# A hybrid retention / HGRN2 decoder layer on eight cores: x tiles ahead of the cosine tables, one logarithm and scan in each step, gamma's power folded into the query's rotary table

## The chip, the cores and the metric

The kernel runs on all 8 NeuronCores of one Trainium2 chip; each core does its own share of the tokens with the same program, and nothing is exchanged between cores. The metric is the device time in microseconds (us) of the slowest core; the time before is the median of 3 runs.

## The reference, cut to what matters

One decoder layer: RMSNorm, one input projection into eight column blocks, two recurrent mixers (retention and HGRN2), an output projection, an MLP, a final norm.

```python
proj = h @ w_in                       # 1024 -> 8 blocks of 512: rq rk rv rg hq hf hi hg
rq = rotary(rq, pos)                  # 4 heads of 128
rk = rotary(rk, pos) * 128 ** -0.5
log_gamma = log(1 - 2 ** (-5 - arange(4)))
o_r, s_ret = chunk_gla(rq, rk, rv, log_gamma, s_ret)
o_r = head_rmsnorm(o_r, ret_norm_w) * silu(rg)       # eps 1e-6
f = lb + (1 - lb) * sigmoid(hf)
o_h, s_hg = chunk_gla(silu(hq) * 128 ** -0.5, 1 - f, hi, log(f), s_hg)
o_h = head_rmsnorm(o_h, hgrn_norm_w) * silu(hg)
x = x + concat(o_r, o_h) @ w_out
x = x + square(relu(rmsnorm(x) @ w_up)) @ w_down
y = rmsnorm(x)
```

`chunk_gla` is S_t = diag(g_t) S_{t-1} + k_t^T v_t, o_t = q_t S_t in chunks; for HGRN2 it needs the running sum of log f inside a chunk, its exponential and the exponential of its negative.

## The kernel before, in words

Each core has 17 tiles of 128 tokens: 16 of the prompt, and tile 16 with the sampled sequences. The program has three stretches. In the first the eight blocks of w_in are loaded in float32, scaled and cast to bfloat16 (`cast_win`, on DVE and ACT), while tiles 0 and 1 are projected. The second is the mixer: steps s = 2 to 16. Step s projects for tile s (and, by pairs of tiles, for s + 1) and runs the recurrences of tile j = s - 2. The third is the output projection and the MLP in six blocks of two or three tiles.

There is no scheduler. Each engine's program is written out by hand, each engine works through its own list in order, and counting semaphores tie the lists together (`v_rotk` counts the rotated key tiles, `a_ln` the logarithms, and so on; `v_`, `a_`, `g_`, `p_`, `d_` say who counts: DVE, ACT, POOL, PE, a DMA). A wait at the head of a list holds all that stands behind it on that engine. This holds for SP too, whose list is only DMA issues.

In one step PE does eight projections into a ring of three PSUM banks (L746 with 256 columns, L756 with 512), and between them the small products: transposes of the rotated q and k (L775, L777), of the decayed k (L785), scores (L793, L801), state updates and outputs. A bank is taken again three projections later, so a projection waits for whoever reads its bank: ACT for silu and tanh, DVE for the rotary products (`rotary`, L1251 and L1252) and the values. The first projection of step s + 1 takes the bank of rk of step s, so it waits for DVE's second `rotary` call of step s. `sums_hg` (L857), ahead of the last projection of a step, waits for `rstd_ret`'s logarithm on ACT (L1623), as both sums use one PSUM bank.

The names that the change touches:

- `log_f` (L1585, ACT), `scan` (L1271, DVE) and `exp_f` (L1594, L1595, L1597, ACT): log f, its running sum, and the exponentials. `kt_qt` (L1280, L1285, DVE) multiplies with them. In an even step both tiles of a pair go through log and scan; the second tile's scan stands behind `rotary(s, 1)`, its `exp_f` at the end of ACT's step. An odd step has none of them.
- `rotated_q`, `rotated_k` (L619, L620, POOL): each adds the rotary products of DVE into bfloat16 q or k.
- The decay within a tile: k is scaled through the values with gamma^-(t+1) (`gtab`), and q is not scaled at all. The output is then off by a factor gamma^-(t+1) in each token. The norm takes that factor out, provided that eps carries it too: `epsr` holds 128 * eps * gamma^-2(t+1), and a second product (L851) adds it to the sums of squares (L850).
- SP: `load_x_mixer(i)` waits for `v_h` (tile i - 2 normed), `load_cs(p)`, the cosine and sine tables of tiles 2p and 2p + 1, waits for `v_rotk` (tile 2p - 3 rotated).
- POOL also issues the DMAs that stage the MLP's weights as bfloat16 in HBM (`stage`), two in each step.

```python
for i in range(5, NT):
    load_x_mixer(i)
    if i % 2 == 0:
        load_cs(i // 2)
```

## Time and profile before

| | |
|---|---|
| median of 3 runs | 919.97 us (918.01 to 921.19) |
| profiled execution, its own time | 921.37 us |
| span of its slowest core (core 6) | 919.8 us |
| spans of all 8 cores | 916.0 to 919.8 us |
| busy in the span: PE, DVE, ACT, POOL | 93%, 47%, 48%, 32% |
| chain that ended last: PE, DMA, ACT, issue, DVE, POOL | 74%, 11%, 5%, 4%, 3%, 1% |
| DMA queues, share of 16 engines: SP's, POOL's | 55.8%, 17.8% |

The span runs from a core's first to its last instruction; the time of the run has some 1.6 us around it. Matmuls overlap one another, so that PE's busy share says that PE seldom stands still, not that it works at its peak. All rows below are of core 6.

### The profile page before, as it was taken

What the parts mean: (1) busy time and instruction counts of PE and PEld (TensorE: products, weight loads), DVE (VectorE), ACT (ScalarE), POOL (GpSimd) and SP (SyncE); (2) the same over time, 40 slices, a digit from 0 to 9 for tenths busy, and PEclk for the clock granted to TensorE, in tenths of its full rate; (3) what the DMA queues carried; (4) which work ended last, traced back from release to release, by engine and by line L of the source; (5) the groups of instructions that cost most, each with busy time, mean ns of one, the idle gap of its engine ahead of it and who ended that gap; (6) DMA issues with size and microseconds to landing.
All of it is one profiled execution on the core that took longest, in us unless ns stands there. A gap on an engine that the chain in (4) does not pass through costs nothing.

```text
span 919.8 us, 18142 instructions; the slowest of 8 cores (916.0 to 919.8 us)
## 1 busy us (share of the span) xinstructions
PE 856.5 (93%) x5907; PEld 520.2 (57%) x5986; DVE 434.0 (47%) x657; ACT 444.0 (48%) x818; POOL 295.9 (32%) x313
## 2 busy tenths in 40 slices
PE   2569999999998999799999999999999999999997
PEld 2336776667666774664456545654465445644763
DVE  3655776776677767421245132532266215721512
ACT  4656877878787765531236222641254115411421
POOL 2202655565445544331015300540045103610220
PEclk9979999999999999999999999999999999999999
DMA  8990699999997019666657984699459965894793
GB/s 254 330 311 24 71 139 122 133 140 116 144 120 113 2 45 314 216 224 230 234 183 235 313 276 183 227 288 310 183 162 322 286 239 183 263 309 151 245 305 148
DMA packets 36990, 186.04 MB, mean 202 GB/s; under 512 B 4514, under 2 KB 6818, under 8 KB 22436
## 3 DMA queue, kind: packets, MB, share of 16 engines
q1 hardware_dynamic: 32020, 166.01, 55.8%
q0 software_dynamic: 4880, 18.88, 17.8%
q8 instruction: 51, 0.84, 0.4%
q14 instruction: 39, 0.32, 0.1%
HBM read 185.92 MB, written 36.70 MB: 242 GB/s over the span
## 4 chain that ended last, share of the span: by engine, by line
PE 74%; DMA 11%; ACT 5%; issue 4%; DVE 3%; POOL 1%; SPq 0%; DVEq 0%; ACTq 0%; POOLq 0%
PE ps L1045 25%; PE ps L1093 22%; PE ps L746 8%; DMA xt<-x 7%; PE ps L941 5%; PE ps L756 4%; DMA wf<-w_in 4%; PE ps L1067 2%; PE ps L960 1%; ACT win L1552 1%; PE ps L916 1%; POOL Sr L636 1%; PE ps L752 1%; PE ps L1012 1%; DVE rt L1251 1%
## 5 line engine op out<-in xcount | busy, mean ns | idle before, releaser
L1045 PE MATMUL ps<-h2T,wring 128*128 128x384 bf16 (+1 forms) x1488 | 233.7, 317 | 0.8
L1093 PE MATMUL ps<-wring,aT 128*128 128x512 bf16 x935 | 210.4, 379 | 1.3
L717 POOL TENSOR_TENSOR aT<-rl 128x384 bf16<-128x384 f32 (+1 forms) x96 | 83.2, 867 | 363.6 <-ACT rl L1788 363.2
L1045 PEld LDWEIGHTS ps<-h2T,wring 128*128 128x128 bf16 x1488 | 144.2, 98 | 81.5
L1788 ACT ACTIVATE rl<-ps 128x384 f32<-128x384 f32 (+1 forms) x192 | 89.4, 472 | 143.3 <-PE ps L1045 138.5
L1093 PEld LDWEIGHTS ps<-wring,aT 128*128 128x128 bf16 x960 | 93.5, 98 | 110.2
L756 PE MATMUL ps<-win,ogT 128*128 128x512 bf16 x525 | 125.1, 383 | 20.9 <-ACT win L1552 13.6
L746 PE MATMUL ps<-ogT,win 128*128 128x256 bf16 x1024 | 126.6, 280 | 9.6 <-ACT vph L1604 3.0
L746 PEld LDWEIGHTS ps<-ogT,win 128*128 128x128 bf16 x1024 | 99.9, 100 | 29.1 <-issue 13.9
L1420 DVE TENSOR_TENSOR aT<-rl 128x384 bf16<-128x384 f32 (+1 forms) x96 | 61.3, 641 | 111.9 <-ACT rl L1788 111.0
L756 PEld LDWEIGHTS ps<-win,ogT 128*128 128x128 bf16 x544 | 51.3, 98 | 68.4 <-issue 17.5
L1397 DVE TENSOR_TENSOR Xb<-Xb,ps 128x512 f32<-128x512 f32 x34 | 21.8, 683 | 104.5 <-PE ps L941 104.5
L1770 ACT ACTIVATE h<-Xb 128x1024 bf16<-128x1024 f32 x17 | 17.9, 1056 | 99.0 <-DVE Xb L1397 99.0
L1429 DVE TENSOR_TENSOR Xb<-Xb,ps 128x512 f32<-128x512 f32 x32 | 20.6, 684 | 92.8 <-PE ps L1093 70.5
L1779 ACT ACTIVATE h2T<-ps 128x1024 bf16<-128x1024 bf16 x17 | 17.4, 1022 | 74.7 <-PE ps L960 74.7
L941 PE MATMUL ps<-wout,ogT 128*128 128x512 bf16 x223 | 50.6, 379 | 0.1
L619 POOL TENSOR_TENSOR qrot<-rt,rt 128x256 bf16<-128x256 f32 x17 | 14.1, 829 | 89.8 <-DVE rt L1252 89.8
L636 POOL TENSOR_TENSOR Sr<-Sr,gtab 128x512 f32<-128x512 f32 x16 | 16.6, 1039 | 81.4 <-DVE Sr L1215 81.4
L641 POOL TENSOR_TENSOR Sh<-Sh,lastP 128x512 f32<-128x512 f32 x32 | 33.5, 1045 | 18.6 <-DVE Sh L1223 18.6
L1407 DVE SCALAR_TENSOR_TENSOR h<-Xb,ss,nffn 128x1024 bf16<-128x1024 f32 x17 | 22.2, 1306 | 33.0 <-ACT ss L1531 33.0
L941 PEld LDWEIGHTS ps<-wout,ogT 128*128 128x128 bf16 x224 | 21.7, 98 | 25.3
L1223 DVE TENSOR_TENSOR Sh<-Sh,ps 128x512 f32<-128x512 f32 x32 | 21.7, 678 | 14.9 <-PE ps L832 14.9
(176 smaller groups left out, 1144.2 us busy)
## 6 DMA issues: line engine op xcount, KB each, us to landing
wring<-wu_s SPq DMA_DIRECT2D x48, 1024.0 KB, 6.0
wring<-wd_s SPq DMA_DIRECT2D x48, 1024.0 KB, 10.7
wf<-w_in SPq DMA_DIRECT2D x16, 1024.0 KB, 12.3
xt<-x SPq DMA_DIRECT2D x17, 512.0 KB, 19.6
Xb<-x SPq DMA_DIRECT2D x17, 512.0 KB, 11.1
wu_s<-w_up POOLq DMA_DIRECT2D x8, 1024.0 KB, 25.9
wd_s<-w_down POOLq DMA_DIRECT2D x8, 1024.0 KB, 50.0
y<-Xb SPq DMA_DIRECT2D x16, 512.0 KB, 11.2
```

Of the source, the lines that this page charges most:

```text
L636: g.tensor_tensor(out=Sr, in0=Sr, in1=bc_last(gtab[:, 0, 1, :], 128), op=ALU.mult).then_inc(g_Sr, 1)
L641: g.tensor_tensor(out=Sh, in0=Sh, in1=last.broadcast_to([128, 4, 128]), op=ALU.mult).then_inc(g_Sh, 1)
L717: g.tensor_tensor(out=aT[:, f, 0:n], in0=rl[m % 4][:, 0:n], in1=rl[m % 4][:, 0:n], op=ALU.mult).then_inc(g_aT, 1)
L746: mm = pe.matmul(ps[bank][:, 256 * k:256 * k + 256].rearrange("p (i t) -> p i t", i=2), lhsT=win[n][:, kc, h * 128:(h + 1) * 128], rhs=hT[ ...
L756: mm = pe.matmul(ps[bank], lhsT=hT[:, i, kc, :], rhs=win[n][:, kc, :], start=kc == 0, stop=kc == 7)
L941: mm = pe.matmul(ps[bank], lhsT=ogT[:, i, mc, :], rhs=wout[:, mc, half * 512:(half + 1) * 512], start=mc == 0, stop=mc == 7)
L1045: mm = pe.matmul(ps[bank][:, 0:n], lhsT=wup[w % NR][:, kc, (f % 4) * 128:(f % 4 + 1) * 128], rhs=h2T[:, kc, 0:n], start=kc == 0, stop=kc == 7)
L1093: mm = pe.matmul(ps[2 * l + half], lhsT=aT[:, 4 * q + f, l * 128:(l + 1) * 128], rhs=wdn[w % NR][:, f, half * 512:(half + 1) * 512], start ...
L1397: op = v.tensor_tensor(out=xh, in0=xh, in1=ps[OP_BANKS[l][half] if b == 0 else 6 + half], op=ALU.add)
L1407: v.scalar_tensor_tensor(out=h2[t % 2], in0=Xb[b % 2][:, l, :], scalar=ss2[:, t % 2, :], in1=nffn, op0=ALU.mult, op1=ALU.mult).then_inc(v_ ...
L1420: v.tensor_tensor(out=aT[:, f, 0:n], in0=rl[m % 4][:, 0:n], in1=rl[m % 4][:, 0:n], op=ALU.mult).then_inc(v_aT, 1)
L1788: a.activation(out=rl[m % 4][:, 0:n], in_=ps[up_bank(b, f)][:, 0:n], func=AF.Relu).then_inc(a_rl, 1)
```

## The change

Three edits in the mixer.

1. SP's queue: the tables of tiles 2p, 2p + 1 are issued behind the x tile 2p + 2, not 2p. `gtab` is loaded right behind the first tables, the constants no longer wait for POOL's memsets, and `epsr` is gone.
2. Every step does `log_f(s)`, `scan(s)` and `exp_f(s)` of its own tile.
3. gamma^(t+1) goes into q: POOL multiplies the table of the coming tile with it (`decayed_cs` into `qtab`, behind `normed_hg`), and `rotary(s, 0)` on DVE multiplies with `qtab`. Its operand order is (head, half, 64) over a table by head; the size of the product, 128x512, is as before. L851 falls away, and the plain eps comes in as the bias of ACT's logarithm.

```diff
             load_cs(0)
+            load_consts(((gtab, gtab_d),), d_gt)
...
-            load_consts(((gtab, gtab_d),), d_gt)
...
-            sp.wait_ge(g_pad, 3)
-            load_consts(((nwT, nwT_d), (masks, masks_d), (epsr[0:2], epsr_d), (rowm, rowm_d)), d_cst)
+            load_consts(((nwT, nwT_d), (masks, masks_d), (rowm, rowm_d)), d_cst)
...
                 load_x_mixer(i)
-                if i % 2 == 0:
-                    load_cs(i // 2)
+                if i % 2 == 0 and i >= 8:
+                    load_cs(i // 2 - 1)
+            load_cs(8)
...
+            def decayed_cs(i):
+
+                if i == 0:
+                    g.wait_ge(d_gt, 16)
+                g.wait_ge(d_cs[i // 2 % 2], 16 * (i // 4 + 1))
+                if i >= 1:
+                    g.wait_ge(v_rotq, i)
+                tab = cs[i // 2 % 2][:, :, i % 2, :].unsqueeze(2).broadcast_to([128, 2, 4, 64])
+                pw = gtab[:, 0 if i < 16 else 1, 2, :].unsqueeze(1).unsqueeze(3).broadcast_to([128, 2, 4, 64])
+                g.tensor_tensor(out=qtab, in0=tab, in1=pw, op=ALU.mult).then_inc(g_qtab, 1)
...
+            decayed_cs(0)
             rotated_q(0)
+            decayed_cs(1)
             rotated_q(1)
             rotated_k(0)
             rotated_k(1)
-            g.wait_ge(d_gt, 16)
+            decayed_cs(2)
...
                 normed_hg(j)
+                if s + 1 < NT:
+                    decayed_cs(s + 1)
                 stage(2 * j)
...
-                pe.matmul(ps[T1], lhsT=ones, rhs=sqr, start=True, stop=False)
-                pe.matmul(ps[T1], lhsT=ones, rhs=epsr[:, 0 if j < 16 else 1, :],
-                          start=False, stop=True).then_inc(p_ssr, 1)
+                pe.matmul(ps[T1], lhsT=ones, rhs=sqr, start=True, stop=True).then_inc(p_ssr, 1)
...
+                if cb == 0:
+
+                    v.wait_ge(g_qtab, i + 1)
+                    pv = ps[bank].rearrange("p (h two d) -> p h two d", h=4, two=2)
+                    for k in range(2):
+                        op = v.tensor_tensor(out=rt[k].rearrange("p (h two) d -> p h two d", two=2), in0=pv,
+                                             in1=qtab[:, k].unsqueeze(2).broadcast_to([128, 4, 2, 64]), op=ALU.mult)
+                    op.then_inc(v_rotq, 1)
+                    return
...
-                if first_half:
-                    scan(s)
-                    rotary(s, 0)
-                    kt_qt(s)
-                    rotary(s, 1)
-                    if s < 16:
-                        scan(s + 1)
-                else:
-                    kt_qt(s)
-                    rotary(s, 0)
-                    rotary(s, 1)
+                scan(s)
+                rotary(s, 0)
+                kt_qt(s)
+                rotary(s, 1)
...
-                if s % 2 == 0:
-                    log_f(s)
+                log_f(s)
                 cast_hg(j, 0)
-                if s % 2 == 0 and s < 16:
-                    log_f(s + 1)
                 if 2 < s < NT - 2:
                     copy_hT(s + 2)
-                if s % 2 == 0:
-                    exp_f(s)
+                exp_f(s)
...
                 rstd_hg(j)
-                if s % 2 == 0 and s < 16:
-                    exp_f(s + 1)
```

ACT in step 3, the first odd step, before: `Sbh` and `Sbr` are the states cast for PE, `ogT` is the copy of a transposed x tile, `sqh` the squares, `rsr` the first norm's logarithm.

```order
L1638 ACTIVATE Sbr<-Sr 128x512
L1647 ACTIVATE Sbh_108<-Sh 128x512
L1545 ACTIVATE ogT<-ps 128x1024
L1616 ACTIVATE sqh<-ps 128x512
L1623 ACTIVATE rsr<-ps 128x512
```

The same place now:

```order
L1650 ACTIVATE Sbr<-Sr 128x512
L1597 ACTIVATE B_1_115<-B_1_95 128x512
L1659 ACTIVATE Sbh_108<-Sh 128x512
L1557 ACTIVATE ogT<-ps 128x1024
L1606 ACTIVATE lastP_121<-B_1_101 128x8
L1607 ACTIVATE B_1_115<-B_1_101 128x512
L1609 ACTIVATE B_1_101<-B_1_101 128x512
L1628 ACTIVATE sqh<-ps 128x512
L1635 ACTIVATE rsr<-ps,epst 128x512
```

The logarithm and the three exponentials of tile 3 now stand between PE's scores and the norm's logarithm that PE waits for. They stood in step 2 before, the logarithm in the middle of ACT's step and the exponentials at its end.

SP's queue from x tile 5 on, before (`xt_91` and `xt_90` are the two x buffers):

```order
L432 DMA xt_91<-x 128x1024
L432 DMA xt_90<-x 128x1024
L445 DMA cs_105<-cs 128x256
L432 DMA xt_91<-x 128x1024
L432 DMA xt_90<-x 128x1024
L445 DMA cs_104<-cs 128x256
```

And now:

```order
L432 DMA xt_91<-x 128x1024
L432 DMA xt_90<-x 128x1024
L432 DMA xt_91<-x 128x1024
L432 DMA xt_90<-x 128x1024
L445 DMA cs_105<-cs 128x256
L432 DMA xt_91<-x 128x1024
```

x tiles 7 and 8 are issued ahead of the tables of tiles 6 and 7; each later pair stands in the same order.

POOL at the end of a step, now: the product of the next table stands between the norm and the staging DMAs.

```order
L652 TENSOR_TENSOR Sh<-Sh,lastP_120 128x512
L664 TENSOR_TENSOR ogT<-t1h,rsh 128x512
L631 TENSOR_TENSOR qtab<-cs_105,gtab 128x512
L608 DMA wu_s<-w_up 256x2048 x2
L647 TENSOR_TENSOR Sr<-Sr,gtab 128x512
```

The third row is the one added; the others stood there in this order.

## Rows read from the trace of the kernel before

**Rows 1.** Steps 7, 8, 15: length; PE, PEld, DVE, ACT, POOL busy; clock, DMA share, GB/s.

```profile
168.38:186.50 18.12, 17.85 (x160) 12.85 (x159) 13.05 (x21) 15.19 (x27) 11.05 (x13) 1.00 1.01 118
186.50:205.32 18.82, 17.73 (x159) 12.70 (x159) 13.56 (x22) 13.05 (x22) 10.13 (x11) 1.00 1.00 141
319.81:337.19 17.38, 17.27 (x167) 12.60 (x167) 11.29 (x19) 12.77 (x20) 9.03 (x11) 1.00 0.01 2
```

**Rows 2.** PE in order of time; L775 marks each step, brackets are idle time ahead.

```profile
94.50 0.39 PE L775 MATMUL ps<-ident,qrot 128*128 128x128 bf16 x4
...
201.56 1.89 PE L756 MATMUL ps<-win,ogT 128*128 128x512 bf16 x8 [0.91 <-ACT rsr L1623]
203.58 1.91 PE L746 MATMUL ps<-ogT,win 128*128 128x256 bf16 x16
...
319.81 0.39 PE L775 MATMUL ps<-ident,qrot 128*128 128x128 bf16 x4
```

**Rows 3.** A wait of PE between 100 and 345 us: total, times, longest.

```profile
PE ps L756 <- ACT rsr L1623: 5.5, 6, 1.0
```

**Rows 4.** ACT in step 8, from the last silu to the exponentials.

```profile
193.39 0.60 ACT L1566 ACTIVATE B<-ps 128x512 f32<-128x512 f32 x1 [1.60 <-PE ps L746]
...
197.35 0.62 ACT L1585 ACTIVATE B<-B 128x512 f32<-128x512 f32 x1
197.87 1.01 ACT L1545 ACTIVATE ogT<-ps 128x1024 bf16<-128x1024 bf16 x1
198.78 0.21 ACT L1594 ACTIVATE lastP<-B 128x8 f32<-128x8 f32 x1
```

**Rows 5.** DVE in step 8: scan, `kt_qt`, the key's rotary products.

```profile
197.17 1.23 DVE L1271 TENSOR_TENSOR_SCAN B<-scanm,B 128x512 f32<-128x512 f32 x1 [0.27 <-ACT B L1585]
...
200.41 0.69 DVE L1280 SCALAR_TENSOR_TENSOR ktP<-B,B 128x512 bf16<-128x512 f32 x1 [0.83 <-ACT B L1597]
201.01 1.22 DVE L1285 SCALAR_TENSOR_TENSOR qtP<-B,B 128x512 bf16<-128x512 f32 x1
...
202.76 0.67 DVE L1252 TENSOR_TENSOR rt<-ps,cs 128x512 f32<-128x512 f32 x1
```

**Rows 6.** POOL in step 8: the first half of `rotated_q`.

```profile
199.78 0.73 POOL L619 TENSOR_TENSOR qrot<-rt,rt 128x256 bf16<-128x256 f32 x1 [3.75 <-DVE rt L1252]
```

**Rows 7.** The same places in step 16, on ACT, DVE and POOL.

```profile
349.25 0.63 ACT L1595 ACTIVATE B<-B 128x512 f32<-128x512 f32 x1 [1.04 <-DVE B L1271]
...
347.94 1.23 DVE L1271 TENSOR_TENSOR_SCAN B<-scanm,B 128x512 f32<-128x512 f32 x1 [0.28 <-ACT B L1585]
...
350.72 1.10 DVE L1280 SCALAR_TENSOR_TENSOR ktT<-B,B 128x512 bf16<-128x512 f32 x1 [0.38 <-ACT B L1597]
...
353.48 0.67 DVE L1252 TENSOR_TENSOR rt<-ps,cs 128x512 f32<-128x512 f32 x1
...
350.54 0.72 POOL L619 TENSOR_TENSOR qrot<-rt,rt 128x256 bf16<-128x256 f32 x1 [3.69 <-DVE rt L1252]
```

**Rows 8.** SP's issues in step 7, and ACT's wait for the x tile.

```profile
183.35 2.80 SPq L432 DMA_DIRECT2D xt<-x  x2
...
204.22 1.06 ACT L1539 ACTIVATE hbf<-xt 128x1024 bf16<-128x1024 f32 x1 [2.30 <-DMA xt<-x]
```

**Rows 9.** DVE's norm at the end of step 6.

```profile
169.38 1.01 DVE L1166 TENSOR_SCALAR hbf<-xt,ss 128x1024 bf16<-128x1024 f32 x1
```

**Rows 10.** L851 between 94.5 and 319.8 us: busy us, mean ns of one.

```profile
L851 PE MATMUL ps<-epsr,ones 128*128 128x512 bf16 x12 | 4.6, 379 | 0.0
```

**Rows 11.** POOL's product with a broadcast table; POOL, DVE and PE in early step 8.

```profile
L636 POOL TENSOR_TENSOR Sr<-Sr,gtab 128x512 f32<-128x512 f32 x16 | 16.6, 1039 | 81.4 <-DVE Sr L1215 81.4
...
187.26 1.27 POOL L653 TENSOR_TENSOR ogT<-t1h,rsh 128x512 bf16<-128x512 f32 x1
...
188.55 0.74 DVE L1262 TENSOR_SCALAR B<-B,homl,lbh 128x256 f32<-128x256 f32 x2 [0.58 <-ACT B L1560]
...
190.88 0.39 PE L801 MATMUL ps<-qtP,ktP 128*128 128x128 bf16 x4
```

More of the change, by code:

```diff
@@ L94, in build_nc @@
     nwT_d = din("nwT", [128, 2])
-    epsr_d = din("epsr", [2, 2, 512], BF16)
     lbl_d = din("lbl", [128, 2, 4])
@@ L98, in build_nc @@
     cs_d = din("cs", [9, 128, 2, 2, 64])
-    gtab_d = din("gtab", [128, 2, 2, 4])
+    gtab_d = din("gtab", [128, 2, 3, 4])
     masks_d = din("masks", [128, 4, 128], BF16)
@@ L119, in build_nc @@
         ident = A("ident", [128], BF16)
-        gtab = A("gtab", [2, 2, 4], F32)
+        gtab = A("gtab", [2, 3, 4], F32)
         masks = A("masks", [4, 128], BF16)
         nwT = A("nwT", [2], F32)
-        epsr = A("epsr", [2, 512], BF16)
+        qtab = A("qtab", [2, 4, 64], F32)
         ones = A("ones", [128], BF16)
@@ L269, in build_nc @@
         d_gt = sem("d_gt")
+        g_qtab = sem("g_qtab")
         a_ss1 = sem("a_ss1")
@@ L374, in build_nc @@
         v_y = sem("v_y")
-        NCST = 4
+        NCST = 3
         FREE = {5: a_tanh, 4: a_silq, 3: a_gate, 7: a_gateh, 0: v_rotq, 1: v_rotk, 2: v_vp, 6: a_vph}
@@ L602, in _ @@
             g.memset(scanm[:, 1, :].rearrange("p (n t) -> p n t", t=8)[:, :, 0:1], 0.0).then_inc(g_scanm, 1)
-            for tile in (epsr, ktz[0], ktz[1]):
+            for tile in ktz:
                 g.memset(tile, 0.0).then_inc(g_pad, 1)
@@ L992, in sample_sums @@
                 sq = (sqr if s < 2 else sqh)[:, 0:256]
-                mm = pe.matmul(ps[7][:, 0:256], lhsT=ones, rhs=sq, start=True, stop=s >= 2)
-                if s < 2:
-                    mm = pe.matmul(ps[7][:, 0:256], lhsT=ones, rhs=epsr[:, 1, 256 * s:256 * s + 256], start=False, stop=True)
-                mm.then_inc(p_sss, 1)
+                pe.matmul(ps[7][:, 0:256], lhsT=ones, rhs=sq, start=True, stop=True).then_inc(p_sss, 1)
             def up_begin(f, c0, c1):
@@ L1252, in rotary @@
                 v.tensor_tensor(out=rt[r0 + 1], in0=pv, in1=bc_mid(tab[:, 1, i % 2, :], 8),
-                                op=ALU.mult).then_inc(v_rotq if cb == 0 else v_rotk, 1)
+                                op=ALU.mult).then_inc(v_rotk, 1)
             def decay(i):
@@ L1325, in _ @@
             v.wait_ge(d_cst, 16 * NCST)
-            v.wait_ge(g_pad, 3)
+            v.wait_ge(g_pad, 2)
             for s in range(2, 17):
@@ L1622, in rstd_ret @@
                     a.wait_ge(g_ogr, j)
-                a.activation(out=rsr, in_=ps[T1 if j < 16 else 7], func=AF.Ln, scale=1.0 / 128).then_inc(a_lr, 1)
+                a.activation(out=rsr, in_=ps[T1 if j < 16 else 7], func=AF.Ln, scale=1.0 / 128, bias=epst[:, 0:1]).then_inc(a_lr, 1)
                 a.wait_ge(a_lr, j + 1)
@@ L1750, in rstd_sample @@
                 a.wait_ge(p_sss, s + 1)
-                if s < 2:
-                    a.activation(out=rsr[:, 0:256], in_=ps[7][:, 0:256], func=AF.Ln, scale=1.0 / 128.0).then_inc(a_ls, 1)
-                else:
-                    a.activation(out=rsr[:, 0:256], in_=ps[7][:, 0:256], func=AF.Ln, scale=1.0 / 128.0, bias=epst).then_inc(a_ls, 1)
+                a.activation(out=rsr[:, 0:256], in_=ps[7][:, 0:256], func=AF.Ln, scale=1.0 / 128.0, bias=epst).then_inc(a_ls, 1)
                 a.wait_ge(a_ls, s + 1)
@@ L1874, in _consts @@
     lg = np.log(gam)
-    gtab = np.zeros((128, 2, 2, 4), dtype=f32)
-    epsr = np.zeros((2, 2, 512), dtype=ml_dtypes.bfloat16)
+    gtab = np.zeros((128, 2, 3, 4), dtype=f32)
     p = np.arange(128)
@@ L1879, in _consts @@
         gtab[:, kind, 0, :] = np.exp(-(j[:, None] + 1) * lg[None, :]) * SCALE
-        e = (128 * EPS * np.exp(-2 * (j[None, :] + 1) * lg[:, None])).reshape(512)
-        epsr[0, kind] = e.astype(ml_dtypes.bfloat16)
-        epsr[1, kind] = (e - epsr[0, kind].astype(np.float64)).astype(ml_dtypes.bfloat16)
+        gtab[:, kind, 2, :] = np.exp((j[:, None] + 1) * lg[None, :])
     gtab[:, 0, 1, :] = np.exp(128 * lg)[None, :]
@@ L1901, in _consts @@
         "gtab": gtab,
-        "epsr": epsr,
         "masks": masks.astype(bf),
```

## The prediction, made before the changed kernel was run

> **What bounds the kernel now.** I read the busy shares first, then the length of each mixer step, then the lists of PE, ACT, DVE and POOL in one step, then SP's. A step is counted from its first transpose of q (L775) to the next one.
>
> Only the mixer is touched. PE is its busiest engine, yet it isn't busy all the time: step 7 takes 18.12 us with PE busy for 17.85, step 8 takes 18.82 with 17.73, and step 15, which has no x tile to transpose, takes 17.38 with 17.27 [rows 1]. ACT and DVE have 13 to 15 us of work in a step. So the even steps carry about 1.1 us in which PE waits, the odd ones about 0.3.
>
> The waits of the even step stand in PE's rows [rows 2]: 0.91 us before the last projection, released by ACT's logarithm for the norm, six times in all [rows 3], and then 0.3 us before the next step's first projection: the one at 201.56 needs 1.73 us (its eight products; the row shows 1.89 with the last one's tail), which is 203.29, and the next starts at 203.58. That one needs the bank of rk, which DVE frees at 202.76 + 0.67 = 203.43 [rows 5].
>
> The third wait is the x tile. ACT stood 2.30 us at 204.22 for a tile issued at 183.35, 20.7 us before [rows 8]. The twelve steps 3 to 14 took 319.81 - 94.50 = 225.3 us [rows 2]; six even and six odd steps of the undisturbed kind would take 6 x 18.82 + 6 x 18.12 = 221.6. So the x tile costs this core 3.7 us.
>
> **SP's queue.** In step 7 SP issued x tiles 11 and 12 right behind the tables, which wait for the key rotation of step 7. Without the tables ahead of it, x tile 11 waits only for the norm of tile 9, at the end of step 6: 169.38 + 1.01 = 170.4 [rows 9], 13 us earlier. With the 20.7 us to landing it is there at 191.1; ACT asks for it at 201.9. The margin is 11 us, and the two loads of 512 KB no longer travel together. Gain: 3.7 us on this core. The tables are issued about 3 us later than now, at the end of the step, and used two steps on: 0. The early `gtab`, the removed wait for the memsets and the removed `epsr` load lie in gaps of SP's list while w_in loads: 0, at most 0.5 either way.
>
> **The matmul with epsr.** Twelve rows of 379 ns each, 4.6 us in all [rows 10]; since matmuls overlap, its real place is shorter. It is worth something only where PE isn't waiting for another engine behind it. In each step PE comes to `sums_hg` and waits there for ACT. A shorter PE list lengthens that wait. I take 0 in the mixer; the bound is 15 x 0.38 = 5.7 us.
>
> **Logarithm and scan in every step.** This is the term that decides. In the even step, ACT's list from the last silu (193.39) is: table load, two short ones, the first log, a cast, the second log (197.35), copy of the x tile (197.87), exponentials (198.78) [rows 4]. Without the second log the copy ends 0.52 us earlier, at 198.26, but the exponentials need the scan, which ends at 197.17 + 1.23 = 198.40 [rows 5]. Step 16 has no second log and shows this: scan until 349.17, exponential at 349.25 after 1.04 us of waiting [rows 7]. So the exponentials start at 198.48, and the norm's logarithm is 0.30 us earlier.
>
> That 0.30 is no gain yet, for the step ends when DVE frees the bank of rk. `kt_qt` works on two inputs in SBUF, as do POOL's halves of `rotated_q`, and they are slow where they meet: `qtP` took 1.22 us where `ktP` took 0.69 [rows 5]. POOL's start hangs on the scan and the rotary products behind it, which don't move. From the start of that POOL row (199.78) to the end of the rotary products is 3.65 us in step 8 [rows 5, 6]. In step 16 DVE began `kt_qt` only 0.18 us behind POOL instead of 0.63, its first half took 1.10 us, and the products ended 353.48 + 0.67 - 350.54 = 3.61 us behind POOL's start [rows 7]. DVE started earlier and ended at the same place. So an earlier exponential gains 0.04 us, not 0.30, and an even step takes 18.78.
>
> The Trainium skill says the same in "SBUF — State Buffer", section "Who interferes with whom": a DVE instruction with two SBUF inputs contends with a POOL instruction that reads SBUF, and the one that comes second waits for the whole instruction. The lengthened rows of both steps agree; by the rule as by the rows the 0.30 is lost, and the sum is the same.
>
> An odd step now has the same list as an even one. The logarithm (0.52 us from start to start), the scan (1.23) and the exponentials (0.63 for a full one) stand ahead of the norm's logarithm [rows 4, 5, 7], and the rotary products of q behind the scan, so that the even step's end is its end too. What it gives back is the 0.3 us of small waits of the odd steps [rows 1]. So an odd step takes 18.78 as well, 0.66 more than 18.12. Steps 3 to 14: 12 x 18.78 = 225.4, against 225.3 measured with the x waits. Step 15 has no x tile, but the wait covers that: it goes from 17.38 to 18.78, +1.4. Steps 2 and 16 are even ones without a moved bound: 0.
>
> The sum for core 6 is then 0.1 + 1.4 = +1.5 us (3.7 given back by the x tiles, 3.8 spent in odd steps). The x waits differ between cores, while the new steps should not; the slowest core is set by who starts the mixer last, which moves this by 0.2 or so. The profiled execution (921.37, span 919.8) would become 922.9; the median, 1.4 below it, becomes 919.97 + 1.5 = **921.5 us**.
>
> **Gamma's power on POOL.** One product of 128x512 by a broadcast table costs POOL 1.04 us [rows 11]. It stands behind `normed_hg`, which belongs to step 7 and ends at 187.26 + 1.27 = 188.53, 2.0 us into step 8 [rows 11]. The table is used in the second half of the step, behind the scan at 197.17 [rows 5], so POOL's time is free. Behind it on POOL stand the staging DMAs, 1 us later than now, which nobody waits for in the mixer, and the next state's decay. It meets DVE's `decay` at 188.55 in even steps. If that pair (0.74) is held up until the product's end at 189.57, it ends at 190.31 and the mask behind it, of the size of the products of 0.67 [rows 5], at 190.98; PE asks for that mask at 190.88 [rows 11]. That is 0.1 us in at most seven even steps; I take 0 and keep 0.7 for the range. The rotary product on DVE keeps its size and one PSUM and one SBUF input: 0; between a gain of 0.1 and a loss of 0.3 for its new operand order.
>
> **Rivals.**
> (a) *The chain through ACT is all that matters* (the contention does not eat the 0.30). Then a step is 18.52, 13 x 0.26 = 3.4 us less: 918.1. For it: PE's larger wait is indeed released by ACT [rows 2]. Against it: step 16, where the earlier exponential didn't move the end [rows 7]. 12%.
> (b) *The even spread makes PE the bound.* PE's own work is about 17.7 us less the removed matmul, so some 17.4; 13 steps of 1.3 us less give 904. For it: ACT has only 13 to 15 us of work in a step [rows 1]. Against it: the waits are chains within a step, and the one from the last silu through log, scan and exponential is as long as before. 8%.
> (c) *Slower: POOL's new product holds DVE up.* If it runs 1.7 us instead of 1.04, or starts 0.7 late, DVE's mask in the even steps is late by 0.7, PE waits in `scores_hg`, and everything behind it in the step moves: 7 x 0.7 = 4.9, so 926.4. It decides from the point where the product ends more than 3.0 us after the step's start. For it: POOL's rows stretch when they meet DVE's. Against it: this margin has to be used up first. 14%.
> (d) *The x waits stay* (the loads land later for being issued early, beside the staging DMAs). Then the 3.7 is not given back: 925.2. Against it: 11 us of margin. 8%.
>
> The forecast itself, within 920 to 923: 58%.
>
> **How the numbers follow.** About 0.3%, 2.8 us, is what a measurement of this kernel can tell from no change. Faster by that takes (b) and half of (a), 14%. Slower takes (c), (d) and a small part of my own case, 25%. The same, 61%. The range leaves out (b) and the upper part of (c): 917.6 to 925.4. The likeliest case's own range is 920 to 923.
>
> **What the profile after would show.** All steps 3 to 15 of one length, near 18.8, with step 15 no shorter; PE waiting 0.8 us for ACT's logarithm in every step, and no small waits in odd steps; no idle time of ACT for x tiles; DVE's `ktP` long instead of only `qtP`; the `qtab` product at 2 to 3 us into the step, near 1.04 us. I am wrong if odd steps stay near 18.1, if even steps fall under 18.6, or if the mask on DVE moves behind its place.

## The result: slower by 4.5 us, with the step lengths as forecast

| | before | after |
|---|---|---|
| median | 919.97 us (918.01 to 921.19) | 924.43 us (923.90 to 926.54) |
| ratio, 95% interval | | 1.0056 (1.0040 to 1.0073) |
| profiled execution | 921.37 us | 924.72 us |
| span of its slowest core | 919.8 us (core 6) | 923.2 us (core 1) |
| busy: PE, DVE, ACT, POOL | 93%, 47%, 48%, 32% | 93%, 49%, 48%, 34% |
| chain: PE, issue, DVE, ACT, DMA, POOL | 74, 4, 3, 5, 11, 1% | 73, 7, 6, 6, 4, 1% |

921.5 was forecast. The time lies inside the range (917.6 to 925.4), 1 us from its upper end and outside the 920 to 923 of the likeliest case. 61% stood on "the same", and it is slower by more than the 0.3% that a measurement can tell. Some executions have the cores of a die at a lower clock and take longer; medians below can include such ones, ratios and core means leave them out. In the chain the DMA share fell from 11% to 4% (the x tiles), and DVE, ACT and issue took it over.

Steps 7, 8 and 15 on core 6, columns as in [rows 1]:

```profile
166.62:185.40 18.78, 17.78 (x160) 12.64 (x158) 13.59 (x20) 14.87 (x26) 11.57 (x13) 1.00 1.00 132
185.40:204.19 18.79, 17.79 (x161) 12.61 (x158) 15.55 (x24) 14.88 (x26) 11.58 (x13) 1.00 1.00 132
317.22:336.04 18.82, 17.53 (x168) 12.36 (x166) 12.24 (x18) 12.67 (x21) 10.02 (x11) 1.00 0.01 2
```

The lengths were 18.12, 18.82 and 17.38. PE has the same 17.8 us of work in step 7, and stands idle for 1.0 us instead of 0.3.

PE's waits on core 6, 100 to 340 us, against six times for the norm's logarithm in [rows 3]:

```profile
PE ps L870 <- ACT rsr L1635: 10.3, 13, 1.0
PE ps L761 <- DVE rt L1271: 2.7, 12, 0.3
```

PE at the end of step 8 on core 6, against [rows 2]:

```profile
200.12 0.38 PE L870 MATMUL ps<-sqh,ones 128*128 128x512 bf16 x1 [0.78 <-ACT rsr L1635]
200.34 1.89 PE L771 MATMUL ps<-win,ogT 128*128 128x512 bf16 x8
202.44 1.91 PE L761 MATMUL ps<-ogT,win 128*128 128x256 bf16 x16 [0.22 <-DVE rt L1271]
```

ACT in step 8, against [rows 4]: one logarithm, then the x tile's copy, then the scan is what the exponentials wait for.

```profile
192.30 0.60 ACT L1578 ACTIVATE B<-ps 128x512 f32<-128x512 f32 x1 [1.60 <-PE ps L761]
...
195.22 0.62 ACT L1597 ACTIVATE B<-B 128x512 f32<-128x512 f32 x1
...
196.26 1.01 ACT L1557 ACTIVATE ogT<-ps 128x1024 bf16<-128x1024 bf16 x1
197.46 0.21 ACT L1606 ACTIVATE lastP<-B 128x8 f32<-128x8 f32 x1 [0.18 <-DVE B L1290]
...
199.30 0.68 ACT L1635 ACTIVATE rsr<-ps,epst 128x512 f32<-128x512 f32 x1
```

DVE in step 8, against [rows 5]: decay and mask at its start, then scan, `kt_qt`, the key's second product.

```profile
187.49 1.53 DVE L1281 TENSOR_SCALAR B<-B,homl,lbh 128x256 f32<-128x256 f32 x2 [0.20 <-ACT B L1572]
188.94 0.68 DVE L1210 TENSOR_TENSOR ATm<-ps,masks 128x512 bf16<-128x512 f32 x1
...
196.08 1.23 DVE L1290 TENSOR_TENSOR_SCAN B<-scanm,B 128x512 f32<-128x512 f32 x1 [0.27 <-ACT B L1597]
...
199.09 0.87 DVE L1299 SCALAR_TENSOR_TENSOR ktP<-B,B 128x512 bf16<-128x512 f32 x1 [0.61 <-ACT B L1609]
199.89 1.21 DVE L1304 SCALAR_TENSOR_TENSOR qtP<-B,B 128x512 bf16<-128x512 f32 x1
...
201.62 0.68 DVE L1271 TENSOR_TENSOR rt<-ps,cs 128x512 f32<-128x512 f32 x1
```

POOL in the same step, against [rows 6, 11]:

```profile
187.78 1.09 POOL L631 TENSOR_TENSOR qtab<-cs,gtab 128x512 f32<-128x512 f32 x1
...
198.69 0.73 POOL L619 TENSOR_TENSOR qrot<-rt,rt 128x256 bf16<-128x256 f32 x1 [3.75 <-DVE rt L1263]
```

From POOL's start (198.69) to the end of DVE's products (201.62 + 0.68 = 202.30) it is 3.61 us, the number that step 16 gave before. The exponentials begin 5.16 us behind the start of the last silu (197.46 - 192.30) instead of 5.39, so 0.23 us earlier, and the step is only 0.04 shorter: `kt_qt` takes 2.1 us instead of 1.9.

Each step from its first transpose of q to the next, from the traces (x: odd steps with an x wait on top; ranges are over the cores):

```
step            2      odd 3..13      even 4..14   15     16             step 10, cores 0 to 7
before        20.50  18.12 + x         18.82      17.39  18.94          18.82 in all
after         20.50  18.73 to 18.79    18.78      18.82  18.93 to 19.00  19.38 21.65 19.40 18.78 18.84 19.94 19.12 19.94
```

Step 10 is the one thing in the trace that no part of the prediction had. PE on core 1 in that step:

```profile
229.95 1.47 PE L761 MATMUL ps<-ogT,win 128*128 128x256 bf16 x12
233.79 0.74 PE L761 MATMUL ps<-ogT,win 128*128 128x256 bf16 x4 [2.37 <-issue]
...
235.60 2.84 PE L771 MATMUL ps<-win,ogT 128*128 128x512 bf16 x8
```

PE stops after 12 of 16 matmuls of one projection, with nothing for it to wait for. Behind the wait eight matmuls take 2.84 us instead of 1.89: the granted clock was at its lower level (0.50, so 1.2 GHz) from 234.1 to 237.5 us. The windows of core 1 around it:

```profile
229.00:234.00 5.00, 2.63 (x29) 2.22 (x27) 2.93 (x7) 0.60 (x1) 1.71 (x3) 1.00 1.02 130
234.10:237.50 3.40, 3.40 (x20) 2.19 (x19) 0.75 (x2) 2.79 (x4) 0.61 (x1) 0.50 0.97 149
```

The wait stands at the same matmul on cores 0, 2, 5 and 7, with 0.45, 0.45, 0.99 and 0.99 us. The trace has DMA queues of the kind "instruction". Six packets of the larger one (51 packets in all) around that place, start in us + duration:

```
before, core 1   186.1+0.9  197.1+1.3  212.6+1.6  223.6+0.9  237.0+1.3  252.0+1.6
after,  core 1   185.3+1.1  198.9+1.2  211.9+1.0  230.8+1.6  240.4+0.9  257.0+1.0
```

These packets of before start 11 to 16 us apart. After, the one that starts at 230.8 comes 19 us behind the last, and PE goes on at 233.79, 1.4 us after its end. On the four other cores PE goes on 0.9 to 1.0 us after the end of the same packet. On those five cores it ends 5.9 to 7.3 us into step 10; on cores 3, 4 and 6 it ends at 4.7 to 5.4, and PE has no such wait above 0.2 us. A long gap alone costs nothing: at about 155 to 173 us one of 16 to 19 us stands on every core of both kernels, and no step is longer for it. All 16 DMA engines were busy in those steps (share 1.00 in the windows of steps 7 and 8), before and after.

### The profile page after: what moved, and what is told of

It is laid out like the page before. It is cut to its first block, busy times and chain, and to the rows that moved or that the text cites. A ratio compares the mean times of both kernels' runs of the same rounds, so it can differ in the third digit from the quotient of the medians.

```text
span 923.2 us, 18232 instructions; the slowest of 8 cores (918.6 to 923.2 us)
## 1 busy us (share of the span) xinstructions
PE 861.2 (93%) x5968; PEld 518.6 (56%) x5968; DVE 453.3 (49%) x657; ACT 447.2 (48%) x818; POOL 313.1 (34%) x329
## 4 chain that ended last, share of the span: by engine, by line
PE 73%; issue 7%; DVE 6%; ACT 6%; DMA 4%; POOL 1%; DVEq 1%; SPq 0%; ACTq 0%; POOLq 0%
PE ps L1055 25%; PE ps L1103 22%; PE ps L761 11%; PE ps L954 5%; DMA wf<-w_in 3%; PE ps L1077 2%; DVE B L1290 2%; DMA xt<-x 1%; DVE rt L1270 1%; ACT B L1609 1%; DVE rt L1271 1%; PE ps L771 1%; ACT sqr L1622 1%; ACT B L1607 1%; ACT B L1597 1%
## 5 line engine op out<-in xcount | busy, mean ns | idle before, releaser
L771 PE MATMUL ps<-win,ogT 128*128 128x512 bf16 x544 | 131.6, 388 | 9.9 <-ACT win L1564 9.9
L761 PEld LDWEIGHTS ps<-ogT,win 128*128 128x128 bf16 x1024 | 99.5, 100 | 30.5 <-issue 17.8
L647 POOL TENSOR_TENSOR Sr<-Sr,gtab 128x512 f32<-128x512 f32 x16 | 16.6, 1039 | 49.4 <-DVE Sr L1225 49.4
L631 POOL TENSOR_TENSOR qtab<-cs,gtab 128x512 f32<-128x512 f32 x17 | 18.1, 1068 | 38.7 <-DMA gtab<-gtab 25.2
```

Of the source, the lines that this page charges most:

```text
L761: mm = pe.matmul(ps[bank][:, 256 * k:256 * k + 256].rearrange("p (i t) -> p i t", i=2), lhsT=win[n][:, kc, h * 128:(h + 1) * 128], rhs=hT[ ...
L771: mm = pe.matmul(ps[bank], lhsT=hT[:, i, kc, :], rhs=win[n][:, kc, :], start=kc == 0, stop=kc == 7)
```

## The experiments

Each was timed in five rounds beside runs of the kernel before on the same chip, except the first. "Core mean" is the mean over the cores of the span in timed executions; it was 915.7 to 915.9 us for the kernel before on each chip, and 921.0 for the changed kernel. Lines of the edits are cut to what differs.

### How large are the x waits usually: the kernel before, profiled again

> The kernel before, unchanged, profiled once more. Its profiled execution had x tile waits that lengthened the odd steps by 2.6 us in the mean of the cores (0.9 to 4.1) and a mean span of 918.1 us, against 915.8 in its timed executions; the queue edit alone gained only 0.8 in core means. Theory: that one profiled execution had larger x waits than this kernel's usual executions, and the 3.7 us of the prediction was mis-sized by this. It expects a mean excess of the odd steps over 18.12 of 0.5 to 1.5 us and a mean span near 916. Rival: the profiler itself makes the waits larger; then the excess is 2 to 3 us again.

ACT's waits for x tiles on core 2, 90 to 345 us, in the first profiled execution, and then in this one:

```profile
ACT hbf L1539 <- DMA xt<-x: 10.2, 5, 2.4
```

```profile
ACT hbf L1539 <- DMA xt<-x: 8.5, 5, 2.7
```

Part of such a wait lies in ACT's slack. What reached the odd steps was 1.5 us in the mean of the cores (0.1 to 2.5), against 2.6 (0.9 to 4.1) in the first profiled execution, at the upper end of what the theory gave. The mean spans were 916.7 and 918.1, both above the 915.9 of the timed ones. The two differ by 1.4 us in the span and by 1.1 in the x waits; by that slope the timed ones would have 1.5 - 0.8 x 1.1 / 1.4 = 0.9, an estimate from two points. Whether profiling itself adds some of it stays open, as this execution too is above the timed mean. Against it: the profiled execution of edit 3 alone, which keeps the old queue, has a mean span of 916.0 against 916.2 in its timed ones.

### Edit 1 alone, on the kernel before

```diff
-                if i % 2 == 0:
-                    load_cs(i // 2)
+                if i % 2 == 0 and i >= 8:
+                    load_cs(i // 2 - 1)
+            load_cs(8)
```

> The kernel before with edit 1's order of x tiles and tables alone. If the x tile's late issue is what ACT waited for, ACT has no idle time for x tiles after the start, steps 3 to 14 take 18.82 and 18.12 us in turn on every core (221.6 us in all), step 15 stays at 17.38, and the time is 2 to 3.5 us under the kernel before, near 917. If the loads are late because of the staging traffic and not because of their issue, it stays at 920. If PE's wait for instructions in step 10 of the changed kernel comes from the new times of these loads, it shows here too, 0.5 to 2.4 us on most cores in step 10 or 11.

This run has the new order of x tiles and tables; the early `gtab`, the removed wait for the memsets and the removed `epsr` load are in the run of edit 3 below.

918.55 us, ratio 0.9990 (0.9981 to 0.9999). No x tile is waited for behind 90 us on any core, and the steps have the bare lengths 18.12, 18.82 and 17.39 but for four: 18.56 and 18.84 in step 7 on cores 2 and 6, where PE waits 0.28 and 0.55 us without a releaser, and 19.46 and 19.43 in step 12 on cores 4 and 5, where the granted clock was 0.81 for 3.9 us. The core mean is 915.1, 0.8 below before. So the mechanism is as described, and its worth in timed executions is 0.8 us, not 3.7; the four long steps make 0.3 us of core mean in the profiled execution, so it may be 1.1.

An instruction wait thus also comes without any removed matmul, though not in step 10.

### Edit 2 alone, on the kernel before

```diff
-                if first_half:
-                    scan(s)
-                    rotary(s, 0)
-                    kt_qt(s)
-                    rotary(s, 1)
-                    if s < 16:
-                        scan(s + 1)
-                else:
-                    kt_qt(s)
-                    rotary(s, 0)
-                    rotary(s, 1)
+                scan(s)
+                rotary(s, 0)
+                kt_qt(s)
+                rotary(s, 1)
```

and the logarithms and exponentials of ACT in the same way.

> The kernel before with edit 2 alone (logarithm, scan and exponentials of the own tile in every step). By my account steps 3 to 14 take 18.8 us each and step 15 goes from 17.38 to 18.8; of the x waits little is left on PE, since ACT no longer has a second set of exponentials behind them. Near 921.5. If an earlier exponential were worth its whole 0.30 us, the steps would take 18.5 and the time would be near 918. If the instruction wait in step 10 comes from the even spread of the steps, it is seen here; if it comes from the removed matmuls, it is not.

928.26 us, ratio 1.0087 (1.0070 to 1.0103). Undisturbed steps take 18.78, step 15 18.82, as in the changed kernel. But the x waits grew. ACT on core 7:

```profile
206.10 1.06 ACT L1532 ACTIVATE hbf<-xt 128x1024 bf16<-128x1024 f32 x1 [2.63 <-DMA xt<-x]
245.21 1.06 ACT L1532 ACTIVATE hbf<-xt 128x1024 bf16<-128x1024 f32 x1 [3.86 <-DMA xt<-x]
284.85 1.06 ACT L1532 ACTIVATE hbf<-xt 128x1024 bf16<-128x1024 f32 x1 [4.45 <-DMA xt<-x]
```

In an odd step the key's rotary products, for which the tables on SP's queue wait, now stand behind a scan and the exponentials; the x tiles behind those tables go out later. On core 7 two were issued at 263.80, and ACT asked for one at 284.85 - 4.45 = 280.4, 16.6 us later; it was 201.92 - 183.35 = 18.6 us before [rows 8]. Steps of up to 22.7 us follow. So edit 2 needs edit 1; the two don't add. PE waits without a releaser on two cores in step 12 (0.89 and 0.34 us), where it costs no step anything, and nowhere in step 10.

### Edit 3 alone, on the kernel before

Order of x tiles and tables, logarithms and scans as before; `decayed_cs`, `qtab`, the plain eps and the early `gtab` as after.

> The kernel before with edit 3 alone: gamma's power in the query's table, POOL's extra product, the matmul with epsr gone. By my account the even steps stay at 18.8, the odd ones lose the matmul's 0.2 us, the x waits stay as before: 0 to 2 us under the kernel before, 918 to 920. If POOL's product held DVE up, even steps would be 19.5 and the time near 925. If the instruction wait comes from where the shorter PE program has its block boundaries, it shows here in step 10 or near it and the time is 921 to 923.

920.16 us, ratio 1.0002 (0.9992 to 1.0012). Odd steps without an x wait take 17.91, 0.21 less: there PE has no wait in front of the removed matmul's place, and its 0.22 us from start to start is gained. Even steps take 18.9 to 19.08, 0.1 to 0.25 more (19.33 and 19.59 in step 8 on two cores, with a granted clock of 0.81). What lengthens them is rival (c) of the prediction, at a small size. DVE and PE in step 8 on core 0, which starts at 186.20:

```profile
188.35 1.73 DVE L1280 TENSOR_SCALAR B<-B,homl,lbh 128x256 f32<-128x256 f32 x2 [0.67 <-ACT B L1578]
190.00 0.67 DVE L1209 TENSOR_TENSOR ATm<-ps,masks 128x512 bf16<-128x512 f32 x1
190.82 0.38 PE L815 MATMUL ps<-qtP,ktP 128*128 128x128 bf16 x4
```

`decay` takes 1.73 us beside POOL's product (188.41 to 189.45) instead of 0.74, the mask ends 4.47 us into the step, and PE's scores start at 4.62 instead of 4.38 ([rows 11]: 190.88 - 186.50). Everything behind them is late by the same 0.24, and the step is 0.24 longer; in steps 12 and 14 it is 0.08 and 0.09. ACT's logarithm takes 0.68 us with eps as its bias instead of 0.59, but the extra length of the step is the mask's. The gain of the odd steps and the loss of the even ones about cancel. The largest wait without a releaser in this run is 0.34 us, in step 9 of one core.

### Edit 2 alone undone, from the changed kernel

> The changed kernel with edit 2 alone undone (logarithms and scans by pairs again; queue and gamma edits stay). Theory that the even spread of edit 2 is the whole loss: steps of 17.9 (odd) and 18.9 to 19.0 (even), step 15 at 17.2, the sum of edit 1 alone (0.999) and edit 3 alone (1.0002), so 918.5 to 919.5 us, ratio 0.998 to 1.0. Rival: the edits don't add up, since the removed matmul also moves PE's instruction loads; with a wait of 1 to 2 us left on a slot that isn't covered it would be 920 to 921.

916.60 us, ratio 0.9971 (0.9960 to 0.9981): 0.3% faster than before, 7.8 us faster than the changed kernel. Steps are those of the run above without x waits: 17.91 and 18.9 to 19.08, 17.17 in step 15, and PE waits nowhere in the mixer for more than 0.33 us without a releaser. The theory holds and was too careful: edit 2 costs more than the whole loss. Edits 1 and 3 together gain 2.9 us, where their own ratios (0.9990 and 1.0002) make 0.7. In core means they make 2.0 together, 0.8 for edit 1 and -0.3 for edit 3; part of the rest is that in the run of edit 3 alone the x waits of the old queue were still there (1.2 us in the mean of the cores, in its profiled execution). How much of it that is stays open.

Where the time lies, as means over the cores in the profiled executions (us): up to the first transpose of q, from there to the first transpose of q of tile 16 (steps 2 to 17), and all behind:

```
                     up to step 2   steps 2 to 17      behind
before                   73.2            298.0              546.9
before, again            72.8            297.1              546.8
edit 1 alone             71.9            295.8              547.1
edits 1 and 3            72.2            295.5              546.8
after                    72.3            301.7              546.8
fastest, below           72.3            292.3              546.7
```

The last column stays within 0.4 us. The first differs by 1.3 between executions, also for edit 1 alone, which changes nothing ahead of step 2. What the edits do is in the middle one.

### The wait in step 10: the changed kernel with PE's instructions shifted

First, the sum of squares in two matmuls, as many PE instructions as before:

```diff
-                pe.matmul(ps[T1], lhsT=ones, rhs=sqr, start=True, stop=True).then_inc(p_ssr, 1)
+                pe.matmul(ps[T1][:, 0:256], lhsT=ones, rhs=sqr[:, 0:256], start=True, stop=True)
+                pe.matmul(ps[T1][:, 256:512], lhsT=ones, rhs=sqr[:, 256:512], start=True, stop=True).then_inc(p_ssr, 1)
```

> The changed kernel with the sum of squares of each tile in two matmuls of 256 columns instead of one of 512: PE's list has as many instructions as before the change, and the same columns as after it. If the wait for instructions hangs on where in the program the fetches fall, it moves or vanishes in step 10, steps 3 to 14 are 18.78 throughout and the time is 921 to 922. If it hangs on the DMA traffic at that time, step 10 still takes 19 to 21.6 us and the time stays at 924.4.

Second, 64 matmuls of 64 columns ahead of PE's first transposes, everything behind them unchanged:

> The changed kernel with 64 small matmuls (64 columns each) in PE's idle time before the first transposes: 128 more instructions in PE's list ahead of all others, the mixer itself word for word as it was. If the wait in step 10 comes from where the fetches of PE's instructions fall in the program, it leaves step 10 and shows, if at all, in other steps; the mean span drops by 0 to 1 us. If it comes from what else the DMA engines do at 225 to 232 us, it stays in step 10 on most cores.

923.34 us, ratio 1.0043 (1.0029 to 1.0058), and 923.75 us, ratio 1.0038 (1.0025 to 1.0052). Core means 920.0 and 919.6, against 921.0. In both, step 10 is 18.78 on every core. So the first expectation had the place right and the time 1.3 us too low; the second held, but for a mean span that dropped by more than 1 us. The waits without a releaser have moved to other places. PE's waits on core 1 of the first, 100 to 340 us, and on core 2 of the second, 100 to 345:

```profile
PE ps L871 <- ACT rsr L1636: 9.5, 12, 1.1
...
PE ps L847 <- issue: 0.5, 1, 0.5
```

```profile
PE ps L870 <- ACT rsr L1637: 8.7, 11, 1.0
...
PE ps L847 <- issue: 0.8, 1, 0.8
PE ps L835 <- issue: 0.5, 1, 0.5
```

There they cost next to nothing (the longest step is 18.94, on one core): they fall behind the last projection that ACT's silu needs, and PE would have waited for ACT's logarithm anyway (12 and 11 waits instead of 13). In step 10 of the changed kernel the wait falls before ACT's last silu, and the whole chain moves with it. So the place hangs on where in PE's list the fetches fall, which the edits set by chance; the cost is 1.0 to 1.4 us of core mean. In medians, with intervals of 1.3 us to either side, the difference is 0.7 to 1.1.

Six of the runs of this document have such waits of PE in the mixer, 19 above 0.25 us in all. Every one of them ends 1.0 to 1.5 us after the end of a packet of the same instruction queue, whose packets start 6 to 21 us apart.

### The key's rotary products ahead of kt_qt, in the changed kernel

```diff
                 scan(s)
                 rotary(s, 0)
-                kt_qt(s)
                 rotary(s, 1)
+                kt_qt(s)
```

> The changed kernel with the key's rotary products ahead of kt_qt on DVE. By my account the step ends when DVE frees the bank of rk, 0.22 us after PE could go on; that wait goes, and the steps fall from 18.78 to 18.56, 13 x 0.22 = 2.9 us less, PE then waits only for ACT's logarithm (0.78 us in each step). If ACT's chain alone sets the step, nothing moves and the steps stay at 18.78.

919.03 us, ratio 0.9993 (0.9982 to 1.0004). Even steps take 18.68 and odd ones 18.40, 18.54 in the mean. DVE in step 8 on core 0:

```profile
198.47 0.68 DVE L1270 TENSOR_TENSOR rt<-ps,cs 128x512 f32<-128x512 f32 x1
199.07 0.68 DVE L1271 TENSOR_TENSOR rt<-ps,cs 128x512 f32<-128x512 f32 x1
199.67 1.05 DVE L1299 SCALAR_TENSOR_TENSOR ktP<-B,B 128x512 bf16<-128x512 f32 x1
200.65 0.68 DVE L1304 SCALAR_TENSOR_TENSOR qtP<-B,B 128x512 bf16<-128x512 f32 x1
```

The products with one PSUM input pass beside POOL's `qrot` at 0.68, and PE's 0.3 us waits for `rt` are gone from all steps; those for ACT's logarithm stay (10.3 us, 13 times). There are two lengths instead of the expected 18.56. The bank's wait is larger than the 0.22 us in PE's row, which counts from the end of the last product's tail: 202.44 - (200.34 + 1.73) = 0.37. And rival (c) of the prediction acts here too: `kt_qt` at the end makes DVE late for the next step, `decay` takes 1.46 us from 2.46 us into step 8, and PE's scores start 4.67 us into the even steps and 4.39 into the odd ones. That is the whole difference of 0.28 between them. So PE's wait for the bank costs 0.38 us in each step (18.78 - 18.40), and in even steps the moved work takes 0.28 of it back. That PE's remaining wait is ACT's is shown by the run with late exponentials below.

### POOL's norm ahead of the query's halves, in the changed kernel

```diff
-                if s < NT:
-                    rotated_q(s)
                 normed_ret(j)
                 if s < NT:
+                    rotated_q(s)
                     rotated_k(s)
```

> The changed kernel with POOL's rotated q behind the norm of the retention output, so that POOL does not read SBUF while DVE runs kt_qt. If the meeting of the two engines is what stretches kt_qt, ktP and qtP take 0.69 us each in every step, the bank of rk is free about 1 us earlier, PE does not wait for it, and the steps are 18.56. If the stretched rows have another cause, ktP or qtP stays at 1.0 to 1.2 us and the steps at 18.78.

925.89 us, ratio 1.0068 (1.0055 to 1.0082). Odd steps 18.40, even 19.76. `kt_qt`, with nothing of POOL beside it, took 0.69 and 0.69, and the 0.3 us waits are gone. But POOL now comes late to the next step. POOL and DVE at the start of step 8, core 0:

```profile
188.61 1.27 POOL L664 TENSOR_TENSOR ogT<-t1h,rsh 128x512 bf16<-128x512 f32 x1
189.84 1.08 POOL L631 TENSOR_TENSOR qtab<-cs,gtab 128x512 f32<-128x512 f32 x1
```

```profile
188.54 2.53 DVE L1280 TENSOR_SCALAR B<-B,homl,lbh 128x256 f32<-128x256 f32 x2 [0.98 <-ACT B L1571]
190.99 0.68 DVE L1209 TENSOR_TENSOR ATm<-ps,masks 128x512 bf16<-128x512 f32 x1
```

The two halves of `decay` (0.74 for both when alone, [rows 11]) take 2.53 us beside two POOL products, and PE waits for the mask:

```profile
PE ps L869 <- ACT rsr L1634: 10.3, 13, 1.0
PE ps L815 <- DVE ATm L1209: 7.1, 6, 1.2
```

That is rival (c) of the prediction as a mechanism, at more than its size (1.2 us in six even steps, where it had 0.7 in seven). The expectation held for `kt_qt` and the bank, and missed this. In the changed kernel itself `decay` took 1.53 and the mask began at 188.94, so that PE had no wait for it.

### The exponentials behind the norm's logarithm, in the changed kernel

```diff
                 scan(s)
                 rotary(s, 0)
-                kt_qt(s)
                 rotary(s, 1)
...
                 values_ret(s)
+                kt_qt(s)
...
-                exp_f(s)
                 square_hg(j)
                 rstd_ret(j)
...
+                exp_f(s)
```

> The changed kernel with exp_f behind the norm's logarithm and exponential on ACT, the key's rotary products straight behind those of the query on DVE, and kt_qt behind the values; PE's transposes and scores wait for both tiles of a pair. Neither the exponentials nor kt_qt then stand on the way to what PE waits for in a step. If the two chains (ACT's list to the norm's logarithm, DVE's list to the bank of rk) are all that PE waits for, the steps come down to PE's own work, 17.5 us, and the time to 905 to 908. If the exponentials come back as another wait (the values' cast, the next step's tanh), the steps stay above 18.

916.16 us, ratio 0.9970 (0.9957 to 0.9982). PE's waits for ACT's logarithm are gone, and two others stand in their place:

```profile
PE ps L808 <- DVE qkT L1192: 6.3, 11, 0.6
PE ps L816 <- DVE ATm L1210: 3.1, 7, 0.9
```

Odd steps take 18.20 and even ones 18.72 to 18.83, not 17.5: DVE's list at the end of a step is now late, and in its first microseconds it meets POOL's norm. The expected 905 to 908 was missed by 8 to 11 us. Taking the wait away was right; that DVE's slack would take the moved work at that place was not.

### Only the even steps changed, on edit 1

```diff
                     scan(s)
                     rotary(s, 0)
-                    kt_qt(s)
                     rotary(s, 1)
+                    kt_qt(s)
                     if s < 16:
                         scan(s + 1)
...
                 cast_hg(j, 0)
-                if s % 2 == 0 and s < 16:
-                    log_f(s + 1)
...
                 rstd_ret(j)
+                if s % 2 == 0 and s < 16:
+                    log_f(s + 1)
```

> The kernel before with edit 1, and two moves in the even steps only: the key's rotary products ahead of kt_qt on DVE, and the pair's second logarithm behind rstd_ret on ACT. Odd steps are left as they were, 18.12. Theory: an even step is held by PE's wait for ACT's norm logarithm (0.9 us, 0.52 of it the second logarithm) and 0.3 us behind it by the key's rotary products; without both it takes 18.82 - 0.52 - 0.3 = 18.0, eight even steps gain 6 us, so 912 to 913.5 us. Rival, from the run with late exponentials: DVE's late kt_qt and the scan behind it push the next odd step's first products, which then takes 18.5 instead of 18.12; the gain is 3 us, so 915 to 916.

918.58 us, ratio 0.9987 (0.9975 to 0.9999), not the expected 912 to 913.5: no better than edit 1 alone. Even steps 18.31, which is 0.51 less; odd steps 18.63, which is 0.51 more. The rival's mechanism holds, and its price was larger. DVE, core 0, end of step 8:

```profile
202.30 2.11 DVE L1272 TENSOR_TENSOR_SCAN B<-scanm,B 128x512 f32<-128x512 f32 x1
204.33 0.65 DVE L1224 TENSOR_TENSOR Sh<-Sh,ps 128x512 f32<-128x512 f32 x1
204.91 0.68 DVE L1293 TENSOR_TENSOR vp<-ps,gtab 128x512 bf16<-128x512 f32 x1
```

Beside POOL's norm (201.69 to 203.33) the scan took 2.11 us instead of 1.23, and PE waited 0.5 us in each odd step for the values behind it.

### Each piece where its engine idles: the fastest version

```diff
                 copy_ktz(j, 1)
+                if not first_half:
+                    scan(s)
                 state_hg(j, 0)
...
+                if first_half:
+                    scan(s)
+                rotary(s, 0)
+                rotary(s, 1)
+                kt_qt(s)
...
                 cast_ret(j)
                 if s % 2 == 0:
                     log_f(s)
+                else:
+                    exp_f(s)
```

with `log_f(s + 1)` behind `rstd_ret(j)` in even steps, and edits 1 and 3.

> The changed kernel's queue and gamma edits, with the work of edit 2 placed by where each engine idles: logarithms by pairs, the second one behind rstd_ret in the even step; the second tile's scan in the odd step, in DVE's idle time between copy_ktz and state_hg, its exponentials in the odd step behind cast_ret, where ACT waits 1.0 us later anyway; kt_qt behind both rotary products in every step. Theory (steps end by chains, so what counts is what stands ahead of ACT's norm logarithm and of DVE's key products): even steps 18.3 to 18.4 as in the run with even steps alone, odd steps 17.9 as with pairs, step 15 at 17.2; 7 x 0.6 + 0.5 = 4.7 us less than the pairs run's 916.6, so 911 to 913 us. Rival: the exponentials in the odd step push ACT's norm logarithm past PE's demand (about 0.5 us of margin), odd steps 18.3, and nothing is left but 0.2 us a step: 915.

915.40 us, ratio 0.9953 (0.9938 to 0.9969), the fastest of all here: 4.3 us faster than before, 9 faster than the changed kernel. Even steps 18.40 to 18.44, odd ones 18.0 (one or two of 18.2 to 18.3), step 15 18.06. It missed the expected 911 to 913 by PE's other wait, on core 0:

```profile
PE ps L870 <- ACT rsr L1638: 5.6, 7, 0.9
PE ps L855 <- ACT Sbh L1662: 3.5, 7, 0.8
```

The exponentials in the odd step did not delay the logarithm but the cast of the HGRN2 state behind them. The rival had the engine right and the instruction wrong.

## Why the prediction was right and where it was wrong

*The steps: right.* An even step was put at 18.78 and took 18.78, an odd one was put at 18.78 and took 18.78 (18.73 in step 3), step 15 was put at 18.78 and took 18.82, steps 2 and 16 are unchanged. PE's wait for ACT's logarithm stands in all 13 steps. The 0.30 us that the missing second logarithm was to free came to 0.23, and `kt_qt` meeting POOL took nearly all of it, as argued from step 16; the run with POOL's norm ahead shows it, with `kt_qt` at 0.69 and 0.69 once POOL is away. The section of the Trainium skill that the prediction names ("Who interferes with whom") calls the SBUF ports shared by DVE and POOL an exclusive lock, which the engine that starts first holds for its whole instruction. The 2.53 us decay and the 2.11 us scan agree with it. Rival (a), without this contention, and rival (b) are out: no step of 3 to 15 is shorter than 18.73.

*POOL's product: free in this kernel, its margin wrong.* It took 1.09 us and ended 3.5 us into step 8 (187.78 + 1.09 - 185.40), past the 3.0 at which I had it decide, and yet the mask (188.94) was in time: PE waited for none. With `decay` at 1.53 the mask ended 4.22 us into the step, and PE asked for it at 4.39. Rival (c) is thus out here by 0.2 us; it acts wherever DVE is later: 0.1 to 0.25 us per even step with edit 3 alone, 0.28 with the key's products ahead, 1.3 with POOL's norm ahead.

*The matmul with epsr: right for this kernel.* Where logarithms stand by pairs its removal gains 0.21 us in each odd step. With a wait in every step there is nothing to gain: edit 2 alone, which keeps the matmul, has the same 18.78. What the sum left out, ACT's logarithm at 0.68 us instead of 0.59, costs nothing there either, since the step ends with DVE's products for the key.

*The failed step: "Gain: 3.7 us on this core".* The mechanism stood (x tiles issued earlier, median time to landing on core 6 12.1 us instead of 19.6, no waits), so rival (d) is out, though its 925.2 lies nearest to the measured time. But the term was read from the slowest core of one profiled execution, and the final subtraction of 1.4 us took that execution's distance from the median for a constant. The x waits themselves were part of what made it long: it had 2.6 us of them in the mean of the cores, and a mean span 2.2 above the timed ones. Edit 1 alone gained 0.8 us of core mean. The term was thus 2.9 us too large, and the forecast was missed by 2.9 (924.43 - 921.5). That the two agree is partly luck, since the next term comes on top.

*What was not in the sum: the instruction wait of step 10*, 0.85 us in the mean of the cores, 2.9 on core 1 with the clock behind it.

In core means the account closes: odd steps 0.61 + 5 x 0.66 = +3.91, even steps 6 x -0.04 = -0.24, step 15 +1.43, step 17 +0.1 to +0.3 (against either profile of before), the wait in step 10 +0.85, x waits -0.8: +5.2 to +5.5, against 921.0 - 915.9 = 5.1 measured. In medians of the slowest core it is 4.5; which core is slowest, and how its own waits fall, moves that by some tenths.

## What to carry to other kernels

A stall whose size varies between cores and executions is to be priced from the spread of the timed spans, not from the slowest core of one profile; if the profiled execution is longer than the median, the stall may be the reason. To spread work evenly over steps did not help here, where each step ends by a chain through several engines: what counts is what stands ahead of the instruction that the busiest engine waits for, and the fastest version here keeps that work out of the chain and puts it into idle time that the timeline shows. Work moved into another engine's slack has to be checked for what that engine meets there, since most of these versions got a new wait where two engines met in SBUF or where the next cast was late.

## What the hardware showed that was not expected

PE can run out of instructions in a stretch where the DMA engines are busy. With all 16 at a share of 1.00, a packet of the instruction queue started 17 to 19 us after its predecessor, and PE stood for 0.45 to 2.37 us at one matmul on five of eight cores. Other instruction counts moved the place, and then it cost next to nothing. That the late packet is the cause is read from the two shifts and from the restarts: all 25 such waits above 0.25 us, in the changed kernel and these six, end 0.9 to 1.5 us after a packet's end. That the other transfers make the packet late is not shown; no run took them away.

After the stall of 2.37 us the granted clock was at its lower level, 1.2 GHz, for 3.4 us, and eight matmuls took 2.84 us instead of 1.89. Waits of 0.78 us in every step left it at 2.4 GHz.
